# Moving the issue of the dense v loads from SyncE to ScalarE in the expert stage

## The diff under test

The loads of v leave SyncE's program, where they stood between those of u, and go into ScalarE's. The first two are issued ahead of ScalarE's first block, and block b's head issues the load for block b + 2, ahead of the high part of v of block b + 1. The load still waits for the low part that frees its buffer; G's load still waits for the product that frees its own.

```diff
 @block.sync
-    def load_v(k, s):
-        sp.dma_start(v_raw[:, s], vv[bass.ds(k, 1), s].rearrange("o p d -> (o p) d")).then_inc(v_in[s], 16)
 ...
     def loads(k, s):
         for e in range(2):
             sp.wait_ge(u_ready, k * 2 + (e - 1))
             load_u(k, e)
-            sp.wait_ge(v_ready, k * 2 + (e - 1))
-            load_v(k, e)
         sp.wait_ge(c_steps, k * 6)
         load_g(k, s)
     for e in range(2):
         load_u(0, e)
-        load_v(0, e)
     load_g(0, 0)
 ...
 @block.scalar
+    def load_v(b):
+        if b >= 2:
+            act.wait_ge(v_ready, b - 1)
+        act.dma_start(v_raw[:, b % 2], vv[b // 2, b % 2]).then_inc(v_in[b % 2], 16)
+
+    load_v(0)
+    load_v(1)
     u_hi_of(0, 0)
     v_hi_of(0, 0)
     u_hi_of(1, 1)
     gelu(0, 0)
     for b in range(BLOCKS):
+        if b + 2 < BLOCKS:
+            load_v(b + 2)
         if b + 1 < BLOCKS:
             v_hi_of(b + 1, (b + 1) % 2)
         if b + 2 < BLOCKS:
             u_hi_of(b + 2, b % 2)
         if b + 1 < BLOCKS:
             gelu(b + 1, (b + 1) % 2)
```

## The computation

```python
eidx = take_along_axis(cidx, ti, axis=-1).reshape(TB, 8 * 16)      # 128 experts for each token
gate = softmax(tv, axis=-1).reshape(TB, 8 * 16)
act  = gelu(einsum('td,tjd->tj', xb, u_tab[eidx]), approximate=False)
out  = einsum('tj,tjd->td', gate * act, v_tab[eidx])
x    = x + out
```

## Baseline

| | |
|---|---|
| time of the profiled execution | 5093.05 us |
| span of its trace | 5091.2 us |
| mean granted TensorE clock | 0.898 of full speed |
| TensorE matmul busy | 4157.7 us (82%) |
| VectorE busy | 3136.0 us (62%) |
| ScalarE busy | 1473.9 us (29%) |
| GpSimd busy | 1363.4 us (27%) |
| loads of u, issue to landing | 256 of 512 KB, median 7.2 us |
| loads of dense v, issue to landing | 256 of 512 KB, median 6.3 us |
| loads of G, issue to landing | 128 of 384 KB, median 8.4 us |
| hardware DMA queue | 465.13 MB, 28.0% of 16 engines |
| software DMA queue (the gathers) | 402.70 MB, 21.2% of 16 engines |

### Its profile

One profiled execution on the slowest core, in us unless ns is written; L12 is line 12 of the kernel. 1 busy time (PEld: TensorE's weight loads), 2 busy tenths in 40 slices (PEclk: granted clock), 3 DMA queues, 4 the chain that ended last, 5 costly groups with the idle time before them and its releaser, 6 DMA issues. The chain is left out here.

```text
span 5091.2 us, 79448 instructions
## 1 busy us (share of the span) xinstructions
PE 4157.7 (82%) x30616; PEld 3540.1 (70%) x30616; DVE 3136.0 (62%) x5966; ACT 1473.9 (29%) x2720; POOL 1363.4 (27%) x862
## 2 busy tenths in 40 slices
PE   6956494855899999999979654858568999999998
PEld 5945484755789867777779444847457888777776
DVE  2065535597798887744421646346967978887444
ACT  2131211238432222222222312113493322222221
POOL 2300011200003577623322001112000045875232
PEclk9976787889999999999989657879799999999999
DMA  3211001203558999979721100012035599999797
GB/s 107 64 50 38 2 11 43 71 24 138 174 154 291 352 363 354 349 259 315 277 76 59 64 15 2 13 41 78 34 149 170 151 315 351 360 375 322 269 313 253
DMA packets 460938, 871.26 MB, mean 171 GB/s; under 512 B 223072, under 2 KB 279200, under 8 KB 456704
## 3 DMA queue, kind: packets, MB, share of 16 engines
q1 hardware_dynamic: 350080, 465.13, 28.0%
q0 software_dynamic: 110592, 402.70, 21.2%
HBM read 805.56 MB, written 61.58 MB: 170 GB/s over the span
## 5 line engine op out<-in xcount | busy, mean ns | idle before, releaser
L2104 PE MATMUL ps<-w_split,c_split 128*128 128x512 f32 x4608 | 1108.9, 394 | 0.0
L153 PE MATMUL ps<-x_split,w_split 128*128 128x384 f32 (+1 forms) x3104 | 1026.4, 331 | 91.7 <-PEq L129 53.9
L2104 PEld LDWEIGHTS ps<-w_split,c_split 128*128 128x128 f32 x4608 | 853.7, 188 | 277.3 <-issue 108.9
L155 PE MATMUL ps<-x_split,w_split 128*128 128x384 f32 (+1 forms) x3104 | 1005.5, 324 | 0.0
L154 PE MATMUL ps<-x_split,w_split 128*128 128x384 f32 (+1 forms) x3104 | 1004.7, 324 | 0.0
L153 PEld LDWEIGHTS ps<-x_split,w_split 128*128 128x128 f32 x3104 | 589.9, 190 | 218.2 <-issue 119.6
L154 PEld LDWEIGHTS ps<-x_split,w_split 128*128 128x128 f32 x3104 | 590.6, 190 | 4.1
L155 PEld LDWEIGHTS ps<-x_split,w_split 128*128 128x128 f32 x3104 | 589.2, 190 | 0.0
L2033 ACT CAST w_split<-arena 128x1024 fp32r<-128x1024 f32 x256 | 268.7, 1050 | 1074.0 <-PE ps L2104 1073.4
L2197 DVE CUSTOM_DVE_ANT_0 arena<-arena 128x1024 f32<-128x1024 f32 x384 | 467.0, 1218 | 106.7 <-DMA arena<-pk_u_rows,rows_sb 81.2
L2066 POOL DMA_INDIRECT arena<-pk_u_rows,arena x128 | 174.7, 1365 | 1179.1 <-DVEq L2262 1025.7
(11 more groups left out here) (394 smaller groups left out, 6140.8 us busy)
## 6 DMA issues: line engine op xcount, KB each, us to landing
arena<-pk_u SPq DMA_DIRECT2D x256, 512.0 KB, 7.2
arena<-pk_v SPq DMA_DIRECT2D x256, 512.0 KB, 6.3
g_scratch<-arena SPq DMA_DIRECT2D x24, 2048.0 KB, 6.3
arena<-g_scratch SPq DMA_DIRECT2D x128, 384.0 KB, 8.4
arena<-w_in SPq DMA_DIRECT2D x28, 1024.0 KB, 5.3
arena<-pk_wq SPq DMA_DIRECT2D x16, 1024.0 KB, 6.4
arena<-cache_k SPq DMA_DIRECT2D x32, 256.0 KB, 2.7
arena<-cache_v SPq DMA_DIRECT2D x32, 256.0 KB, 3.6
```

What stands on the lines that cost most here:

```text
L153: pe.matmul(out, lhi, rhi, start=(n == 0), stop=False)
L155: last = pe.matmul(out, llo, rhi, start=False, stop=(n == len(terms) - 1))
L2104: done = pe.matmul(ps[:, 1 + 2 * j + n, :], c_of[hc], vs[:, s, hv, n * 512:(n + 1) * 512], start=first and m == 0, stop=last and m == 2, s ...
```

## Measured

Run time stayed within half a per cent, down by 0.45%.

The changed kernel takes 5058.9 us (median of 8 runs, 5049.71 to 5076.32) against 5086.2 us (8 runs). The ratio is 0.9955, 95% interval 0.9938 to 0.9972: 0.45% faster, about 23 to 27 us. The forecast was 5082 us with "within 0.2%" as the likeliest case, in a range that began at 5066 us. The time is outside that range.

A forecast was written before the change was run, and what follows sets the result against it. The prediction took TensorE to bound the expert stage. From 5086.8 us it took 5 for G's waits and 1 for the first loads, added 1 for ScalarE heads that aren't idle, giving about 5082 us, between 5066 and 5100.

The forecast's parts named there:

- within 0.2%: Whole kernel: the changed time stays within 0.2% of the time before, chance 0.50; faster 0.30, slower 0.20.
- TensorE bounds the stage: Expert stage, heaviest stretch: TensorE is what bounds it, busy 97.56 of 100 us.
- The issue is free for ScalarE: Head of a block, after the GELU: one 0.33 us DMA issue fits into about 4.9 us of ScalarE idle time.
- The 1 us set aside for places where ScalarE isn't idle: Block heads where ScalarE isn't idle: the added issue costs about 1 us in all.
- The later v load does no harm: Load of v in a block: issued 2.8 us later, it still has 15.5 us for a median landing of 6.3 us.
- G goes out earlier and perhaps 20 us of waits vanish: SyncE's queue: G leaves most of a block earlier, removing VectorE's waits for G, perhaps 20 us in both layers.
- VectorE has slack there, so I count a quarter, 5 us: VectorE's waits for G: only a quarter of the perhaps 20 us removed counts as gain, 5 us.
- The first loads are worth under 1 us each: Start of each stage: first v loads go out beside those of u, a gain of under 1 us each.
- The rival, gathers that lose their share to a second queue: DMA engines: v's own ring takes share from gathers, a quarter of about 80 us reaches TensorE, 5107 us; slower side 0.20.

## Afterwards

### Why the prediction was wrong

The kernel took 5058.9 us, where 5082 us was forecast, between 5066 and 5100. The main cause: the change let G's load go out a median of 6.6 to 7.2 us earlier, and with it VectorE's late waits for G vanished (19.8 us in 11 waits, then none). Behind three of these waits TensorE had stood still for 3.15 to 4.57 us and then run at 1.2 GHz. The two expert stages became 25.2 us shorter. With all loads left on SyncE and G only put ahead of the second v load of its pair, the kernel was as fast as the changed one (ratio to the kernel before 0.9957, against 0.9955). With v on ScalarE's queue but G held back to its old moment, it was no faster than before (1.0010).

- **TensorE bounds the stage: right on average, and misleading.** It was busy 97.56 of 100 us in the heaviest stretch. What was missing was not spread evenly. From block 49 to 87 it was 14.0 us in the first layer and 13.6 us in the second, and much of it lay in a few long stalls, after which the clock was low as well. Those were what could be won.
- **The issue is free for ScalarE: right.** ScalarE is idle for 4.9 us ahead of its copy of v in either kernel. The 0.34 us issue didn't even come after the GELU, as forecast; it began 0.13 us into it (2008.00 against 2007.87) and ran beside it. The 1 us set aside for places where ScalarE isn't idle does not show: its idle time ahead of the copy of v is 1070.8 us in all, 1073.4 us before.
- **The later v load does no harm: right.** No wait for v appears, and the dense v loads land in a median of 6.8 us (6.3 before).
- **G goes out earlier and perhaps 20 us of waits vanish: right.** They were 19.8 us in the profiled execution. That the figure fits so closely is partly luck, as such waits fall differently in each execution.
- **"VectorE has slack there, so I count a quarter, 5 us": this is the step that failed.** The waits were priced at a quarter because VectorE has idle time on average. Measured by itself, with only G's place changed, the term was 22.6 us (5084.76 to 5062.15); with VectorE's wait for G taken away and G sent as late as ever, it was 20.7 us (5086.46 to 5065.73). VectorE's slack (80.05 us busy of 100) is an average. At the moment of the wait, the addition that frees a PSUM bank for TensorE stood right behind the gate product in VectorE's order. In block 80 of the first layer a wait of 3.90 us left TensorE idle for 4.57 us, the matmuls behind it then ran at 1.2 GHz, and the block took 6.2 us more. In block 86 of the second layer a wait of only 1.76 us came on top of one for a gathered row, and the block took 5.3 us more:

```profile
4643.07 1.22 DVE L2197 CUSTOM_DVE_ANT_0 arena<-arena 128x1024 f32<-128x1024 f32 x1 [3.92 <-DMA arena<-pk_u_rows,rows_sb]
...
4648.35 0.56 DVE L2187 TENSOR_TENSOR arena<-arena 128x384 f32<-128x384 f32 x1 [1.76 <-DMA arena<-g_scratch]
...
4650.54 1.92 PE L2116 MATMUL ps<-arena 128*32 128x512 f32 x4 [3.15 <-DVE x_sb L2270]
4652.39 0.69 PE L153 MATMUL ps<-x_split,w_split 128*128 128x384 f32 x1
4652.87 0.53 PE L154 MATMUL ps<-x_split,w_split 128*128 128x384 f32 x1
4653.19 0.53 PE L155 MATMUL ps<-x_split,w_split 128*128 128x384 f32 x1
...
4654.09 0.34 PE L155 MATMUL ps<-x_split,w_split 128*128 128x384 f32 x1
```

  (Timeline of VectorE and TensorE in the kernel before: start, duration, instruction, idle before it.) VectorE had just waited 3.92 us for a gathered row there, so the slack was already used up when G failed to come, and part of the 5.3 us belongs to that row. Other waits cost nothing: in block 90, where no small matmul waits for VectorE, waits of 3.26 and 4.78 us left the pace unchanged (49.9 us from the GELU of block 89 to that of block 95, in both kernels and both layers).
- **The first loads are worth under 1 us each: wrong in sign, and small.** From the first load of u to the first GELU it took 11.97 and 12.83 us before, 14.04 and 14.30 us after. The first u block now shares the engines with v's queue: in the first layer ScalarE began on it 3.56 us behind the issue before, 4.63 us after. With the start left as it was and only the order changed it took 12.80 and 12.86 us.
- **The rival, gathers that lose their share to a second queue, did not come.** VectorE's waits for those rows are 78.3 us after, 81.2 us before. The forecast for this case, 5107 us, lay outside its own range. The Trainium skill, DMA: Bandwidth & Descriptors, section Issuing engines are not separate DMA queues, says that DMAs started by different engines end on the same 16 DMA engines and interleave, so a second issuing engine saves only sequencer time. The runs agree: v on a queue of its own, with G held back to its old moment, gave a ratio of 1.0010.

What stays open: the three blocks that waited long for G and then stalled (56 and 86 in the second layer, 80 in the first) account for 4.2 + 5.3 + 6.2 = 15.7 us of the 25.2 between the two traces. Their waits for G were 2.79, 1.76 and 3.90 us, 8.5 us in all; in each of them VectorE had also just waited for a gathered row (4.76, 3.92 and 1.21 us). The rest is mostly made of stalls that waits for gathered rows began, without G, such as blocks 56 and 70 of the first layer (2.8 and 4.1 us more than after the change), and such stalls fall elsewhere in each execution. In a kernel that sent G's packets at the old moment but let VectorE multiply by a G long there, the ratio was 0.9960, so the wait carries most of the gain. Whether G's earlier packets also help the gathers a little was not isolated. Outside the stretches from first to last gate product the two profiled executions differ by 3.9 us more, mostly in parts of the kernel that the change doesn't touch. Over the six profiled executions of all kernels told of here that remainder ranges from 2628 to 2645 us, so such a difference is within the variation between executions.

### What to carry to other kernels

A load that is wanted once in two blocks, and whose own wait was met long ago, should not stand behind one that still waits for a buffer: look at each queue for a load that is held only by its neighbour, and compare the longest landing in the busy stretch (here 20.6 us), not the median (8.4 us), with the time between its issue and its use. When an engine with "slack" waits late, ask what stands behind that wait in its order; if it frees a PSUM bank or a buffer for the bounding engine, price the wait in full and add the slow clock behind it. Where a change moves work to another engine, test the order without the move: here the order alone gave a gain that can't be told from the change's.

### What the runs showed of the hardware

- A load of 384 KB whose median landing is 8.4 us took up to 20.6 us while the DMA engines were busy with gathers and dense loads (from 1900 to 2000 us their share was 0.98, at 352 GB/s), and up to 22.1 us with v's packets in another queue.
- After 4.57 us of idle time TensorE's granted clock was 0.50 (1.2 GHz), after 3.15 us likewise (0.50 from 4651 to 4654 us); in both places the matmuls of 384 columns began 0.32 us apart at first, and 0.17 us apart later. So 3.9 us of waiting on VectorE became 6.2 us in the kernel's pace.
- ScalarE's queue issued a 512 KB load in 0.34 us while its GELU ran.
